# The mixers' opening with its loads reordered, twelve of them issued from ScalarE's queue

## The chip, the cores and the metric

The kernel runs on one core of a Trainium2 chip. The metric is device time in microseconds. TensorE (PE) multiplies, VectorE (DVE), ScalarE (ACT) and GpSimd (POOL) work elementwise, and SyncE (SP) issues transfers. Each engine runs its own list of instructions in order, and the lists meet only at semaphores. A DMA is issued by an engine's list, runs on 16 shared DMA engines, and raises a semaphore when it has landed.

## What is computed

One step of a decoder layer for a prompt of 2048 tokens and a sample group of 8 x 4 tokens, 2080 in all, with 1024 features:

```python
def _layer(x, p, S0, conv_prefix, lw):
    h = _rmsnorm(x, lw['g_mix_pre'])
    proj = h @ lw['w_in']
    q, k, v, r, glr, u, vs = jnp.split(proj, SPLIT_POINTS, axis=-1)
    gate_logit = (glr @ lw['w_gla_gate'] + lw['b_gla_gate'])
    g = jax.nn.log_sigmoid(gate_logit) / GLA_TAU
    ...
    o, S_new = _gla(qh, kh, vh, gh, S0)          # gated linear attention, chunks of 64
    o = _rmsnorm(o, lw['g_gla_out']) * jax.nn.silu(r)
    s_out, v_rows = _sgu(jax.nn.gelu(u), jax.nn.gelu(vs), ...)   # u * (W_s LN(v) + b)
    mix = jnp.concatenate([o, s_out], axis=-1) @ lw['w_out']
    x = x + _rmsnorm(mix, lw['g_mix_post'])
    f, conv_new = _conv_ffn(_rmsnorm(x, lw['g_ffn_pre']), ...)
    x = x + _rmsnorm(f, lw['g_ffn_post'])
    gate = jax.nn.sigmoid(_rmsnorm(x, lw['g_ple_in']) @ lw['w_ple_gate'])
    x = x + _rmsnorm((p @ lw['w_ple']) * gate, lw['g_ple_post'])
```

The gate features glr are 16 columns of the projection (RANK = 16). All is float32.

## The kernel before

The layer runs as phases with a barrier between them: the input projection (phase_in), the mixers with the output projection (phase_mix), the up projection with its convolution, the down projection, and the per-layer embedding. Large products are made of float32 operands split in two: a rounded high half (wh, xh) and the rest (wl, xl). A product is then three: high with high, high with low, low with high.

phase_in goes over the columns of w_in in chunks of 128 (in_chunks). The first eight are v and the SGU's v, in rows of tokens. The other 13 (q and k, r, u, and last the gate features) are made with features on partitions: chunk (L381) takes for each of 5 blocks of 416 tokens 8 x 3 products of 128 x 128 weights with 416 columns (L393). ScalarE copies each block out of PSUM (evacuate, L287), and SP stores it (L167) to the scratch tensor proj_features. The last chunk holds 16 useful columns: cols ends with COL_GLR, and its 128 columns reach over those of u. ScalarE rounds each weight chunk (round_up), VectorE makes its low half (split_w), and GpSimd multiplies it by the gain beforehand (gains).

phase_mix works through 16 tiles of 128 tokens, t = 0 to 15, and then the sample as a 17th. Its steps overlap: in step t TensorE runs mix_front(t) (the gate products of tile t + 1, the turning of tile t's keys, its scores, its SGU position mix), the output projection of tile t - 2 in four pieces (project), the average of squares of tile t - 1, and the state products of tile t (mix_products: make_kv, within_chunk, from_state, mix_crossed, mix_last). In step 2 the first piece of the projection comes ahead of mix_front. The gate products (gate_logits, L803) of tile t need load_first(t): three transfers, q and k (L672), gate features (L673) and the SGU's v (L674). load_second(t) brings v (L683) and r, u (L684). Both alternate between two buffers: load_first(t) from t = 2 waits until tile t - 2's queries, keys and normed v are made.

The output weights come in 8 chunks of 512 KB through 4 buffers (load_w, L690): chunk k from 4 on waits for the split of chunk k - 4 (w_ready, split_w, L1504), after ScalarE has rounded it (round_w, L1166). The residual's rows (load_rest, L698) wait for up.x_summed or, for the first two, for all 8 weight splits, as they share memory with the weight buffers.

Before the loop the SGU's position weights are loaded (spatial_raw), turned by TensorE (L991), copied by VectorE and masked by GpSimd; TensorE sums them (L995, position_sums), and VectorE adds the sums, times the norm's bias, to the position bias (L1644, shifted). The convolution's taps, bias and prefix come as 20 rows (flat, ffn_rows) and are turned by TensorE in step 1 (L1024).

All of phase_mix's transfers are issued by SP, in one written order. At the opening: two for the gate, load_first(0), load_first(1), spatial_raw, four constants, load_second(0), weight chunks 0 to 3, three for the rows, load_second(1), load_first(2), weight chunks 4 to 7, five for the sample, gain_rows, eight copies of spatial_s, load_rest(0), the sample's state, v, and r with u, and then the loop from t = 1 on, which begins with load_first(t + 2) and ends with load_second(t + 1). ScalarE's list begins with a table load (L1193) and the logarithms of tile 0 (soft_logs, first line L1115).

Of the kernel before, what the change touches and what calls it, by code (L numbers as in the profile page):

```python
# [87 lines left out]
def phase_in(nc, rows, xh, xl, w_in, gain, pt_scratch, v_scratch, vs_scratch, ident, consts):  # L88
# [5 lines left out]
    with ctx:  # L94
# [62 lines left out]
        def _(sp):  # L157
# [66 lines left out]
        def _(dve):  # L224
# [48 lines left out]
        def _(act):  # L273
            def round_up(n):
# [4 lines left out]
                slot_free(act, n)  # L279
                nc.scalar.activation(wh[:, slot[n]], raw(n)[:, :, :], ACT.Copy).then_inc(high, 1)  # L280
# [52 lines left out]
            for n in range(wide, n_chunks):  # L333
                func = ACT.Copy if n < wide + 4 or n == n_chunks - 1 else \
                    (ACT.Silu if n < wide + 8 else ACT.Gelu_apprx_tanh)
                for b in range(NBLK):
                    m = first_bank + (n - wide) * NBLK + b
                    evacuate(m, m % BANKS, slice(0, P), TB, func, acc[(m - first_bank) % BANKS])
# [4 lines left out]
        def _(pe):  # L343
# [118 lines left out]
class MixerConsts:  # L462


    def __init__(self, nc, ctx):
        sb = lambda n, s, d=F32: ctx.enter_context(nc.sbuf_tensor(f"mc_{n}", s, d))
        self.average = sb("average", [P, P], F32R)
        self.gate_w = sb("gate_w", [RANK, H * DK])
# [16 lines left out]
class SampleTiles:  # L485


    def __init__(self, nc, ctx):
        sb = lambda n, s: ctx.enter_context(nc.sbuf_tensor(f"sample_{n}", s, F32))
        self.qk, self.ru, self.glr = sb("qk", [P, 4, TS]), sb("ru", [P, 2 * H, TS]), sb("glr", [RANK, TS])  # L490
# [64 lines left out]
def phase_mix(nc, a, pt_scratch, v_scratch, vs_scratch, residual, store, state_out, sample_state_out, vn_out,  # L555
# [4 lines left out]
    with ctx:  # L560
# [22 lines left out]
        glr = two("glr", [RANK, P])  # L583
# [80 lines left out]
        def _(sp):  # L664
            def load_first(t):
# [7 lines left out]
                sp.dma_start(glr[s][:, :], pt_scratch[12 * P:12 * P + RANK, here]).then_inc(a_in[s], 16)  # L673
# [12 lines left out]
            def load_w(k):  # L686
                if k >= 4:

                    sp.wait_ge(w_ready, k - 3)
# [14 lines left out]
            with nc.allow_non_contiguous_dma(reason="a few hundred values, features on partitions"):  # L704
                for out, src in ((m.gate_w[:, :], a["w_gla_gate"][0]),
# [4 lines left out]
                sp.dma_start(spatial_raw[:, :, :], a["w_spatial"][0].rearrange("h t s -> t h s"))\  # L710
                    .then_inc(spatial_in, 16)
                for out, src in ((m.gain_out[:, :], a["g_gla_out"][0].rearrange("(p c) -> p c", c=1)),
                                 (m.ln_gain[:, :], a["g_sgu_ln"][0].rearrange("(h p) -> p h", p=P)),
                                 (m.ln_bias[:, :], a["b_sgu_ln"][0].rearrange("(h p) -> p h", p=P)),
# [2001 lines left out]
```

## Time and profile before

| | us |
|---|---|
| median of 3 runs | 2763.69 (2760.49 to 2766.4) |
| profiled execution | 2763.86 |
| its span | 2762.1 |
| TensorE busy | 2625.0 (95%) |
| VectorE, ScalarE, GpSimd busy | 1045.7, 881.0, 500.7 |
| phase_in, up to | about 529 |
| mixers | about 532 to 907 |

A timeline row gives start, duration, engine, line, operation, out<-in and, in brackets, how long the engine idled before it and what ended the wait. A row of windows gives a stretch, its length, then for each engine busy time and number of instructions, the clock that TensorE was granted (1.00 is 2.4 GHz, 0.50 is 1.2 GHz), the mean busy share of the DMA engines and GB/s. Issues of transfers stand under SPq: their duration is the time that SP's queue took for them, not that of the transfer.

### The profile page before, as it was taken

What the parts mean: (1) busy time and instruction counts of PE and PEld (TensorE: products, weight loads), DVE (VectorE), ACT (ScalarE), POOL (GpSimd) and SP (SyncE); (2) the same over time, 40 slices, a digit from 0 to 9 for tenths busy, and PEclk for the clock granted to TensorE, in tenths of its full rate; (3) what the DMA queues carried; (4) which work ended last, traced back from release to release, by engine and by line L of the source; (5) the groups of instructions that cost most, each with busy time, mean ns of one, the idle gap of its engine ahead of it and who ended that gap; (6) DMA issues with size and microseconds to landing.
All of it is one profiled execution on the core that took longest, in us unless ns stands there. A gap on an engine that the chain in (4) does not pass through costs nothing. (4 is left out here: it accounts for less than half of the span.)

```text
span 2762.1 us, 37024 instructions
## 1 busy us (share of the span) xinstructions
PE 2625.0 (95%) x13752; PEld 2369.2 (86%) x13752; DVE 1045.7 (38%) x1703; ACT 881.0 (32%) x1778; POOL 500.7 (18%) x610
## 2 busy tenths in 40 slices
PE   6999999769999899999999999999699999988998
PEld 5789999657877799999999999999588888866887
DVE  4300000158785643444444444434412243324332
ACT  4411111234454533333333333333321232214332
POOL 2100000126454211111111111110000013221222
PEclk9999999869899999999999999999899999998999
DMA  4211222353343411111111111111644485633221
GB/s 153 94 58 60 73 69 69 106 142 104 104 138 125 152 54 41 57 35 58 37 55 37 55 40 52 40 52 58 203 107 115 124 256 163 198 111 116 85 86 42
DMA packets 271442, 257.16 MB, mean 93 GB/s; under 512 B 16904, under 2 KB 233532, under 8 KB 271324
## 3 DMA queue, kind: packets, MB, share of 16 engines
q1 hardware_dynamic: 271362, 256.12, 30.2%
q8 instruction: 47, 0.77, 0.1%
q14 instruction: 33, 0.27, 0.0%
HBM read 178.81 MB, written 77.26 MB: 93 GB/s over the span
## 5 line engine op out<-in xcount | busy, mean ns | idle before, releaser
L2033 PE MATMUL up_acc<-xh,up_wh 128*128 128x416 f32 x1760 | 619.6, 352 | 0.0
L2033 PE MATMUL up_acc<-xl,up_wh 128*128 128x416 f32 x1760 | 616.5, 350 | 0.0
L2033 PE MATMUL up_acc<-xh,up_wl 128*128 128x416 f32 x1760 | 616.1, 350 | 0.0
L1964 DVE SCALAR_TENSOR_TENSOR up_conv<-up_up,ffn_features,up_conv 128x416 f32<-128x416 f32 (+1 forms) x440 | 283.9, 645 | 570.2 <-ACT up_conv L1886 558.0
L2033 PEld LDWEIGHTS up_acc<-xh,up_wl 128*128 128x128 f32 x1760 | 330.1, 188 | 4.2
L2033 PEld LDWEIGHTS up_acc<-xl,up_wh 128*128 128x128 f32 x1760 | 330.8, 188 | 2.8
L2033 PEld LDWEIGHTS up_acc<-xh,up_wh 128*128 128x128 f32 x1760 | 329.9, 187 | 2.9
L2344 PE MATMUL down_acc<-down_wh,down_sh 128*128 128x512 f32 x748 | 293.3, 392 | 22.3 <-DVE down_sl L2271 22.3
L1880 ACT ACTIVATE up_up<-up_acc 128x416 f32<-128x416 f32 (+1 forms) x220 | 113.0, 514 | 606.6 <-PE up_acc L2033 606.6
L2344 PE MATMUL down_acc<-down_wl,down_sh 128*128 128x512 f32 x748 | 292.6, 391 | 0.0
L2344 PE MATMUL down_acc<-down_wh,down_sl 128*128 128x512 f32 x748 | 292.4, 391 | 0.0
L2344 PEld LDWEIGHTS down_acc<-down_wh,down_sh 128*128 128x128 f32 x748 | 141.4, 189 | 52.6 <-DVE down_sl L2271 22.9
L2271 DVE TENSOR_TENSOR down_sl<-lanes,down_sh 128x2816 fp32r<-128x2816 f32 x34 | 110.6, 3254 | 191.9 <-ACT down_sh L2227 187.2
L1823 POOL COPY tail<-up_up 128x2 f32 (+1 forms) x44 | 22.8, 517 | 821.2 <-ACT up_conv L1886 821.2
L2344 PEld LDWEIGHTS down_acc<-down_wh,down_sl 128*128 128x128 f32 x748 | 141.4, 189 | 29.8
L2344 PEld LDWEIGHTS down_acc<-down_wl,down_sh 128*128 128x128 f32 x748 | 141.5, 189 | 29.1
L232 DVE TENSOR_TENSOR in_wl<-in_raw,in_wh 128x1024 fp32r<-128x1024 f32 x19 | 31.3, 1654 | 337.9 <-ACT in_wh L280 337.9
L287 ACT ACTIVATE in_outs<-in_acc 128x416 f32<-128x416 f32 (+2 forms) x86 | 47.2, 549 | 338.2 <-PE in_acc L393 194.2
L1886 ACT ACTIVATE up_conv<-up_acc,ffn_features 128x416 f32<-128x416 f32 x220 | 154.7, 703 | 0.0
L393 PE MATMUL in_acc<-xh,in_wh 128*128 128x416 f32 x416 | 146.2, 351 | 0.0
L393 PE MATMUL in_acc<-xl,in_wh 128*128 128x416 f32 x416 | 145.7, 350 | 0.0
L393 PE MATMUL in_acc<-xh,in_wl 128*128 128x416 f32 x416 | 145.4, 350 | 0.0
(288 smaller groups left out, 4189.6 us busy)
## 6 DMA issues: line engine op xcount, KB each, us to landing
lanes<-hidden SPq DMA_DIRECT2D x34, 1408.0 KB, 7.5
hidden<-up_conv SPq DMA_DIRECT2D x110, 208.0 KB, 1.9
up_raw<-in_w_up SPq DMA_DIRECT2D x44, 512.0 KB, 3.9
proj_features<-in_outs SPq DMA_DIRECT2D x65, 208.0 KB, 1.9
up_x_area<-in_w_down SPq DMA_DIRECT2D x40, 256.0 KB, 5.3
in_raw<-in_w_in SPq DMA_DIRECT2D x19, 512.0 KB, 4.1
lanes<-x SPq DMA_DIRECT2D x17, 512.0 KB, 4.2
in_x<-in_x_prompt SPq DMA_DIRECT2D x16, 512.0 KB, 3.7
```

What stands on the lines that cost most here:

```text
L232: nc.vector.tensor_tensor(wl[:, slot[n]], raw(n)[:, :, :], wh[:, slot[n]].bitcast(F32), ALU.subtract).then_inc(ready, 1)
L287: nc.scalar.activation(out[bank][rows, 0:width], acc[rows, 0:width], func)\
L393: last = nc.tensor.matmul(acc[bank][:, 0:TB], w[:, s, k, :], x[:, k, b * TB:(b + 1) * TB], start=(k == 0 and p == 0), stop=(k == KC - 1 an ...
L1823: nc.gpsimd.tensor_copy(tail[:, at, 0:2].rearrange("p a c -> p (a c)"), up[NBLK - 1][:, LAST:LAST + 2])
L1880: nc.scalar.activation(up[b][:, 2:2 + prompt], a[:, 0:prompt], ACT.Copy)
L1886: nc.scalar.activation(conv[b][:, :], a[:, 0:TB], ACT.Identity, scale=taps[:, at, 2:3].rearrange("p a c -> p (a c)"), bias=bias[:, at]).th ...
L1964: last = nc.vector.scalar_tensor_tensor(out=out, in0=x(c), in1=out, scalar=taps[:, at, c:c + 1].rearrange("p a c -> p (a c)"), op0=ALU.mul ...
L2033: last = nc.tensor.matmul(acc[b][:, 0:TB], w[kind][:, k, :], x[:, k, b * TB:(b + 1) * TB], start=(k == 0 and p == 0), stop=(k == KC - 1 an ...
L2271: nc.vector.tensor_tensor(sl[s][:, :, :], raw[s][:, :, :], sh[s][:, :, :].bitcast(F32), ALU.subtract).then_inc(split, 1)
L2344: last = nc.tensor.matmul(acc[s][:, :], x[s][:, k, :], ww[:, k, :], start=(k == 0 and p == 0), stop=(k == FC - 1 and p == 2))
```

## The change

Three things. First, the last chunk of phase_in takes only its 16 useful columns: the rounded halves stand in weight columns 0 to 15 and the low halves in columns 16 to 31, so that two passes of products (with xh and xl) give 32 rows of features, whose sum is made later by a gate weight matrix that holds w_gla_gate twice (32 rows). Stores and loads of the gate features are 32 rows.

Second, SP's order in phase_mix: load_second(0), load_second(1), load_first(2) and load_first(3) come directly behind load_first(1); load_second(2) behind the sample's first five loads; load_rest(1) behind load_rest(0); and the rest of the sample's loads go into the loop at t = 3. The loop begins at t = 2.

Third, twelve transfers are issued at the head of ScalarE's list: spatial_raw, four constants, weight chunks 0 to 3 and the three for the rows. Besides, the sums of the position weights go to PSUM bank acc[0] instead of m_acc, and TensorE's wait for shifted moves from the first position mix to the turning of the rows in step 1.

```diff
@@ phase_in @@
                 for b in range(NBLK):
+                    used = 2 * RANK if n == n_chunks - 1 else P
                     store(first_bank + (n - wide) * NBLK + b,
-                          pt_scratch[(n - wide) * P:(n - wide + 1) * P, b * TB:(b + 1) * TB], slice(0, P), TB)
+                          pt_scratch[(n - wide) * P:(n - wide) * P + used, b * TB:(b + 1) * TB], slice(0, used), TB)
...
             def split_w(n):
                 dve.wait_ge(high, n + 1)
+                if n == n_chunks - 1:
+                    nc.vector.tensor_tensor(wh[:, slot[n], :, RANK:2 * RANK], raw(n)[:, :, 0:RANK],
+                                            wh[:, slot[n], :, 0:RANK].bitcast(F32), ALU.subtract).then_inc(ready, 1)
+                    return
...
+                if n == n_chunks - 1:
+                    nc.scalar.activation(wh[:, slot[n], :, 0:RANK], raw(n)[:, :, 0:RANK], ACT.Copy).then_inc(high, 1)
+                    return
                 nc.scalar.activation(wh[:, slot[n]], raw(n)[:, :, :], ACT.Copy).then_inc(high, 1)
...
+                    if known(c) and c == n_chunks - 1 - wide:
+
+                        for k in range(KC):
+                            for p, x in enumerate((xh, xl)):
+                                last = nc.tensor.matmul(acc[bank][0:2 * RANK, 0:TB], wh[:, s, k, 0:2 * RANK],
+                                                        x[:, k, b * TB:(b + 1) * TB],
+                                                        start=(k == 0 and p == 0), stop=(k == KC - 1 and p == 1))
+                        last.then_inc(summed, 1)
+                        continue
@@ phase_mix, SP @@
             def load_w(k):
-                if k >= 4:
-
-                    sp.wait_ge(w_ready, k - 3)
+                sp.wait_ge(w_ready, k - 3)
...
-                for out, src in ((m.gate_w[:, :], a["w_gla_gate"][0]),
+                for out, src in ((m.gate_w[0:RANK, :], a["w_gla_gate"][0]), (m.gate_w[RANK:2 * RANK, :], a["w_gla_gate"][0]),
                                  (m.gate_b[:, :], a["b_gla_gate"][0].rearrange("(c p) -> p c", p=P))):
                     sp.dma_start(out, src).then_inc(gates_in, 16)
                 load_first(0)
                 load_first(1)
-                sp.dma_start(spatial_raw[:, :, :], a["w_spatial"][0].rearrange("h t s -> t h s"))\
-                    .then_inc(spatial_in, 16)
...
             load_second(0)
-            for k in range(4):
-                load_w(k)
-            at = 0
-            for rows in ffn_rows:
-                sp.dma_start(flat[at:at + rows.shape[0], :], rows).then_inc(rows_in, 16)
-                at += rows.shape[0]
             load_second(1)
             load_first(2)
+            load_first(3)
             for k in range(4, KC):
                 load_w(k)
...
+            load_second(2)
             sp.wait_ge(rows_turned, n_cols)
             sp.dma_start(gain_rows[:, :], a["g_mix_post"][0].partition_broadcast(P)).then_inc(gain_in, 16)
-            sp.wait_ge(spatial_cut, 1)
-            sp.wait_ge(diag_zeroed, 1)
...
             load_rest(0)
+            load_rest(1)
+
+            def load_sample_rest():
...
-            for t in range(1, LAST + 1):
+            for t in range(2, LAST + 1):
                 if mixes(t + 2):
                     load_first(t + 2)
+                if t == 3:
+                    load_sample_rest()
...
@@ phase_mix, TensorE @@
                 pe.wait_ge(v_normed, t * 4 + 4)
-                if t == 0:
-                    pe.wait_ge(shifted, 1)
...
-            nc.tensor.matmul(m_acc[:, :], state[1][:, 0, :], m.spatial[:, :, :].rearrange("p h t -> p (h t)"),
+            nc.tensor.matmul(acc[0][:, :], state[1][:, 0, :], m.spatial[:, :, :].rearrange("p h t -> p (h t)"),
...
                 if t == 1:
+                    pe.wait_ge(shifted, 1)
                     pe.wait_ge(rows_in, 16 * len(ffn_rows))
@@ phase_mix, ScalarE @@
+            with nc.allow_non_contiguous_dma(reason="a few hundred values, features on partitions"):
+                nc.scalar.dma_start(spatial_raw[:, :, :], a["w_spatial"][0].rearrange("h t s -> t h s"))\
+                    .then_inc(spatial_in, 16)
+                for out, src in ((m.gain_out[:, :], a["g_gla_out"][0].rearrange("(p c) -> p c", c=1)),
+                                 (m.ln_gain[:, :], a["g_sgu_ln"][0].rearrange("(h p) -> p h", p=P)),
+                                 (m.ln_bias[:, :], a["b_sgu_ln"][0].rearrange("(h p) -> p h", p=P)),
+                                 (m.spatial_b[:, :, :], a["b_spatial"][0].partition_broadcast(P))):
+                    nc.scalar.dma_start(out, src).then_inc(loaded, 16)
+            for k in range(4):
+                nc.scalar.dma_start(wraw[k][:, :], a["w_out"][0][k * P:(k + 1) * P, :]).then_inc(w_in[k], 16)
+            at = 0
+            for rows in ffn_rows:
+                nc.scalar.dma_start(flat[at:at + rows.shape[0], :], rows).then_inc(rows_in, 16)
+                at += rows.shape[0]
```

## Rows read from the trace of the kernel before

**Rows 1.** The page, TensorE: busy time, share of the span, instructions.

```profile
PE 2625.0 (95%) x13752; PEld 2369.2 (86%) x13752; DVE 1045.7 (38%) x1703; ACT 881.0 (32%) x1778; POOL 500.7 (18%) x610
```

**Rows 2.** Windows: stretch, length, busy time by engine, granted clock, DMA share, GB/s.

```profile
500.00:520.00 20.00, 20.00 (x108) 19.79 (x107) 0.00 (x0) 2.46 (x5) 0.00 (x0) 1.00 0.12 43
...
540.00:560.00 20.00, 12.09 (x79) 8.49 (x80) 14.60 (x48) 9.77 (x22) 8.33 (x10) 0.50 0.98 244
...
580.00:600.00 20.00, 0.99 (x3) 0.27 (x1) 7.95 (x13) 6.20 (x12) 5.56 (x4) 0.59 0.78 198
...
620.00:640.00 20.00, 20.00 (x168) 15.87 (x165) 16.88 (x43) 11.16 (x34) 10.69 (x11) 1.00 0.25 84
```

**Rows 3.** Timeline of TensorE in the opening of the mixers.

```profile
538.12 1.19 PE L803 MATMUL mix_zt_acc<-mix_glr,mc_gate_w 16*128 16x128 f32 x4 [9.50 <-DMA mix_vs<-proj_vs]
...
555.37 1.13 PE L862 MATMUL mix_ks_acc<-mix_v,mix_k_tok 64*64 64x128 f32 x16 [0.52 <-DVE mix_scores L1423]
...
561.88 1.22 PE L803 MATMUL mix_zt_acc<-mix_glr,mc_gate_w 16*128 16x128 f32 x4 [1.02 <-DMA mix_vs<-proj_vs]
...
580.36 0.63 PE L911 MATMUL mix_out_acc<-mix_wh,mix_sl 128*128 128x512 f32 x1
601.25 1.22 PE L803 MATMUL mix_zt_acc<-mix_glr,mc_gate_w 16*128 16x128 f32 x4 [20.25 <-DMA mix_vs<-proj_vs]
...
606.38 0.63 PE L911 MATMUL mix_out_acc<-mix_wh,mix_sh 128*128 128x512 f32 x1
```

**Rows 4.** Timeline of SP's queue: issues of transfers.

```profile
539.91 3.24 SPq L690 DMA_DIRECT2D mix_wraw<-in_w_out  x4
...
549.73 2.86 SPq L673 DMA_DIRECT2D mix_glr<-proj_features  x1
...
568.69 10.67 SPq L690 DMA_DIRECT2D mix_wraw<-in_w_out  x4
...
589.18 0.36 SPq L698 DMA_DIRECT2D mix_res<-in_x_prompt  x1
...
596.91 0.42 SPq L674 DMA_DIRECT2D mix_vs<-proj_vs  x1
```

**Rows 5.** Timeline of VectorE, 554 to 604 us.

```profile
554.40 0.41 DVE L1402 SCALAR_TENSOR_TENSOR mix_q_state<-mix_qk,mix_e_cum 128x256 f32<-128x256 f32 x1
...
584.53 4.62 DVE L1504 TENSOR_TENSOR mix_wl<-mix_wraw,mix_wh 128x1024 fp32r<-128x1024 f32 x4
603.79 0.50 DVE L1423 COPY_PREDICATED mix_scores<-mc_causal,mix_ks_acc 128x128 f32<-128x128 int32 x2 [14.64 <-PE mix_ks_acc L827]
```

**Rows 6.** Windows again: the DMA engines while the opening loads run.

```profile
534.00:540.00 6.00, 1.19 (x4) 0.92 (x4) 1.11 (x8) 0.59 (x2) 1.15 (x6) 0.50 0.93 222
540.00:544.00 4.00, 2.26 (x9) 1.67 (x9) 1.55 (x6) 1.28 (x4) 0.72 (x2) 0.50 0.73 213
544.00:559.00 15.00, 8.98 (x66) 6.14 (x66) 12.94 (x43) 8.48 (x18) 7.61 (x9) 0.50 1.08 260
559.00:568.00 9.00, 7.82 (x64) 6.43 (x62) 2.97 (x12) 4.11 (x12) 1.59 (x2) 0.51 0.06 20
```

**Rows 7.** Timeline of GpSimd: tile 2's last key, tile 1's squares.

```profile
582.39 0.91 POOL L1279 TENSOR_TENSOR mix_k_end<-mix_qk,mix_e_end 128x256 f32<-128x256 f32 x1
587.43 2.85 POOL L1261 TENSOR_TENSOR mix_square_l<-mix_square,mix_square_h 128x512 fp32r<-128x512 f32 x1 [4.12 <-ACT mix_square_h L1091]
```

**Rows 8.** Windows of 2 us: the granted clock at two places.

```profile
572.00:574.00 2.00, 1.78 (x16) 1.43 (x14) 1.28 (x4) 0.03 (x1) 0.00 (x0) 0.50 0.04 14
...
608.00:610.00 2.00, 2.00 (x8) 1.57 (x7) 1.97 (x4) 0.12 (x2) 1.92 (x3) 0.81 0.00 0
```

**Rows 9.** Timeline of ScalarE at the mixers' start.

```profile
532.24 1.28 ACT L1193 ACT_TABLE_LOAD   x1 [3.06 <-PEq L413]
539.41 0.62 ACT L1115 ACTIVATE mix_z<-mix_zt_acc,mc_gate_b 128x128 f32<-128x128 f32 x2 [5.89 <-PE mix_zt_acc L803]
```

**Rows 10.** Timeline of TensorE's weight loads: the second gate products.

```profile
540.15 0.92 PEld L803 LDWEIGHTS mix_zt_acc<-mix_glr,mc_gate_w 16*128 16x128 f32 x4 [1.14 <-DMA mix_vs<-proj_vs]
```

More of the change, by code:

```diff
@@ L467, in __init__ @@
         self.average = sb("average", [P, P], F32R)
-        self.gate_w = sb("gate_w", [RANK, H * DK])
+        self.gate_w = sb("gate_w", [2 * RANK, H * DK])
         self.gate_b = sb("gate_b", [P, 2])
@@ L582, in phase_mix @@
         qk, vs, v, ru, vn = up.qk, up.vs, up.v, up.ru, up.vn
-        glr = two("glr", [RANK, P])
+        glr = two("glr", [2 * RANK, P])
         q_state, q_in, k_in, k_end = up.q_state, up.q_in, up.k_in, up.k_end
@@ L733, in _ @@
                 sp.dma_start(out, src).then_inc(s_loaded, 16)
+            load_second(2)
             sp.wait_ge(rows_turned, n_cols)
             sp.dma_start(gain_rows[:, :], a["g_mix_post"][0].partition_broadcast(P)).then_inc(gain_in, 16)
-            sp.wait_ge(spatial_cut, 1)
-            sp.wait_ge(diag_zeroed, 1)
-            for q in range(SEQS):
-                sp.dma_start(m.spatial_s[SL * q:SL * q + SL, :, SL * q:SL * q + SL], m.spatial[0:SL, :, 0:SL])\
-                    .then_inc(diag_in, 16)
-            load_rest(0)
-            for f in range(2):
-                sp.dma_start(x.state[head_rows(f)].rearrange("p b q e -> p (b q) e"), by_half(a["state_gla"][0])[f])\
-                    .then_inc(s_state_in, 16)
-            sp.wait_ge(s_v_zeroed, 1)
-            for f in range(2):
-                sp.dma_start(x.v[64 * f:64 * f + TS, :], v_scratch[tokens, :]).then_inc(s_v_in, 16)
-            sp.dma_start(x.ru[:, :, :], pt_view[:, 4:12, tokens]).then_inc(s_ru_in, 16)
-            for t in range(1, LAST + 1):
+            load_rest(0)
+            load_rest(1)
+            def load_sample_rest():
+                sp.wait_ge(spatial_cut, 1)
+                sp.wait_ge(diag_zeroed, 1)
+                for q in range(SEQS):
+                    sp.dma_start(m.spatial_s[SL * q:SL * q + SL, :, SL * q:SL * q + SL], m.spatial[0:SL, :, 0:SL])\
+                        .then_inc(diag_in, 16)
+                for f in range(2):
+                    sp.dma_start(x.state[head_rows(f)].rearrange("p b q e -> p (b q) e"), by_half(a["state_gla"][0])[f])\
+                        .then_inc(s_state_in, 16)
+                sp.wait_ge(s_v_zeroed, 1)
+                for f in range(2):
+                    sp.dma_start(x.v[64 * f:64 * f + TS, :], v_scratch[tokens, :]).then_inc(s_v_in, 16)
+                sp.dma_start(x.ru[:, :, :], pt_view[:, 4:12, tokens]).then_inc(s_ru_in, 16)
+            for t in range(2, LAST + 1):
                 if mixes(t + 2):
                     load_first(t + 2)
+                if t == 3:
+                    load_sample_rest()
                 if projects(t - 3):
@@ L760, in _ @@
                                      x.state[head_rows(f)].rearrange("p b q e -> p (b q) e")).then_inc(s_stored, 16)
-                if t >= 2 and projects(t - 1):
+                if 2 <= t - 1 and projects(t - 1):
                     load_rest(t - 1)
@@ L1193, in _ @@
             act.preload_act_table_set("natural_log_exp_and_others")
-            act.wait_ge(gates_in, 32)
+            act.wait_ge(gates_in, 48)
             soft_logs(0)
@@ L1643, in _ @@
             for h in range(HS):
-                last = nc.vector.scalar_tensor_tensor(out=m.spatial_b[:, h, :], in0=m_acc[:, h * P:(h + 1) * P],
+                last = nc.vector.scalar_tensor_tensor(out=m.spatial_b[:, h, :], in0=acc[0][:, h * P:(h + 1) * P],
                                                       scalar=m.ln_bias[:, h:h + 1], in1=m.spatial_b[:, h, :],
```

16 lines of the change are left out of this document (6 added, 10 removed).

## The prediction

> **What bounds the kernel now.** I read the page first, then the windows across the stretch that the diff touches, then the timeline of each engine there. TensorE is busy for 95% of the span [rows 1], so the time is TensorE's work plus the few gaps in it. The windows show where gaps are [rows 2]: 500 to 520 us is full, 540 to 560 is part full at half the clock, and 580 to 600 holds 0.99 us of TensorE work in 20 us. So two kinds of saving count at full value: work taken from a full stretch, and a shorter gap in the opening of the mixers.
>
> The timeline of TensorE names the gaps [rows 3]. The first product of the mixers starts at 538.12 after 9.50 us of idle, released by the last load of tile 0, so the input projection ended at 528.6; the gate products of tile 2 wait 1.02 us for their load at 561.88; those of tile 3 start at 601.25 after 20.25 us of idle, also for a load. I call them the first, the small and the big gap.
>
> Why is tile 3 late? The queue of SP answers [rows 4]. load_first(3) is three transfers, and it stands in the loop behind the loads of the weight chunks 4 to 7, the sample's loads, the eight copies of spatial_s, load_rest(0) and the state. The queue is held by the weight chunks from 568.69 to 579.36 and at 589.18 by the residual, which waits for the last weight split. Tile 3's third transfer is therefore issued at 596.91, although its buffers came free long before: its waits are for tile 1's keys, normed v and queries, and the last of them, VectorE's queries, end at 554.40 + 0.41 = 554.8 [rows 5].
>
> **The change part by part.**
> (1) The last chunk of the projection (gate features, 16 columns of use). Before: 5 blocks x 8 x 3 = 120 products. After: 5 x 8 x 2 = 80, with high and low halves side by side as 32 weight columns. A full 20 us holds 107 to 108 products [rows 2], 0.187 us each. The moving operand stays 416 columns wide, so I keep the pitch: 40 x 0.187 = 7.5 us off a stretch without a gap. Bounds: the narrower weight load might let the pitch fall by a few per cent (80 x 0.01 = 0.8 more), or it might leave the pitch and halve the clock (a rival below). The evacuation (one pass of ScalarE per block, against 16 x 0.187 = 3.0 us of products) stays hidden, as do GpSimd's gain, the smaller rounding and the smaller split, which run during chunk 19. The last store has a quarter of the bytes; I count nothing for it. Part (1): -7.5 us.
>
> (2) load_first(3) moved ahead of the weights. It can now be issued at 554.8. The DMA engines are saturated until about 559 and nearly idle from there to 568 [rows 6], so it lands near 560, and TensorE wants it at 580.8, behind the nine products of which the last starts at 580.36 [rows 3]. That gap goes. What is late next? Turning tile 2's keys needs k_end, ready at 582.39 + 0.91 = 583.3 [rows 7], because VectorE does log_decays(2) only after three weight splits. The position mix needs v_norm(2), done when VectorE goes on to the weight splits at 584.53 [rows 5]. Then average_squares(1) needs split_squares(1), which GpSimd ends at 587.43 + 2.85 = 590.28 [rows 7], behind ScalarE's rounding of the weight chunks. So the projection of tile 0 goes on not at 606.38 [rows 3] but, after four averages of 0.2 to 0.3 us, at about 591.4: 15.0 us earlier. VectorE says the same: its last weight split ends at 584.53 + 4.62 = 589.15, and mask(2) then follows in place of 603.79 [rows 5]: 14.6. The ends: 15.4 if VectorE's wait for the position mix closes up too, 13 if the clock comes up later than it does now. The mean granted clock of 608 to 610 is 0.81 [rows 8], a rise from 0.50 to 1.00 at about 608.8, 2.4 us after the projection goes on at 606.38. Beginning at 591.4 it should rise as soon, but the stretch before is thinner; each of the 15 products costs 0.2 us more at 1.2 than at 2.4 GHz (512 columns), 2 us for ten. I take -14.5.
>
> The queue's other moved items. Of SP's list, load_second(2) is issued at about 582 instead of behind tile 3's load at 596.91, before make_kv(2) wants it at about 597; load_rest(1) and load_first(4) come near 590. The thirteen transfers of the sample's rest (at some 0.4 to 0.8 us each, as their like in [rows 4], up to 10 us of SP's time) go to step 3, behind load_first(5), where SP then waits for the first finished tile in any case; their users come in steps 4 to 6, some 20 us a step. These cost nothing; if that cover went, they would cost their 10 us once. The w_ready wait of load_w is unchanged in effect.
>
> (3) The small gap. load_first(2) was issued from 549.26 with a queue so full that the 8 KB of the gate features took 2.86 us to issue [rows 4]. Four weight chunks and the convolution rows no longer stand before it on SP's queue. It should land before 560.9: -1.0 us, between 0 and -1.0.
>
> (4) The shifted wait moves from the first position mix to the turning of the rows, and the sums go to another PSUM bank. A wait of TensorE may go there, but the next product, make_kv(0) at 555.37, is released by VectorE's mask(0) [rows 3], and VectorE is in unbroken work. Nothing.
>
> (5) Twelve issues on ScalarE. They stand before its table load. The table load started at 532.24 and took 1.28, and the first z started at 539.41 [rows 9]: 5.9 us of slack. On SP the four weight chunks among the twelve took 3.24 us together [rows 4], and the other eight about 0.5 each: 7.2 us. No row shows an issue from ScalarE. At SP's pitch the table load ends at 532.3 + 7.2 + 1.3 = 540.8, 1.4 us late for z; at 0.45 us each, the shortest common issue, 532.3 + 5.4 + 1.3 = 539.0, not late. A second cost lies in the transfers. Load 1 (tile 1) was already what released the second gate products: the weight load at 540.15 waited for it [rows 10]. Now spatial_raw and the constants move beside the loads of tiles 0 and 1 rather than behind them, and one more small load (the second half of gate_w, 0.4 us) stands ahead of both on SP. Spatial_raw is 256 KB, at the 0.22 MB/us of 534 to 540 [rows 6] 1.2 us, and the thousand elements of four bytes cost something like that again. Both lateness terms act on the same moment, the second gate products, behind which the turning of spatial and then VectorE's whole chain stand; so they do not add. I take +2.0 us, from 0 (all hidden) to +5.
>
> The Trainium skill has a rule against this part: "DMA: Bandwidth & Descriptors", section "Issuing engines are not separate DMA queues", says that issuing from several engines saves only the sequencer's time, as all run on the same 16 DMA engines. By it ScalarE's help brings at best the 7.2 us of SP's issuing, of which nothing lies on the path. The rows agree in so far as TensorE's first and second gate products wait for landings while the DMA engines are 93% busy [rows 6]; my sum gives the second queue no gain either.
>
> **Sum.** -7.5 - 14.5 - 1.0 + 2.0 = -21.0 us. The profiled execution took 2763.86 us around a span of 2762.1 us (1.8 us outside it), and it lies 0.2 us from the median 2763.69. So the span becomes 2741.1 and the time 2742.9 us, -0.76%. From the ends: with the opening free, 15.4 for the gap and the pitch gain, -24.7 (2739); with +5 for the opening, -13 and no small gap, -15.5 (2748). After the opening the mixers keep TensorE full, in 620 to 640 for 20 of 20 us [rows 2], so the shift passes to the end; later clock dips may differ by a us or two. Range 2738 to 2750.
>
> **Rivals.**
> (a) The two queues share the engines by turns and tiles 0 and 1 get half the rate. The rates of 534 to 540 and 540 to 544 [rows 6] give 1.33 and 0.85 MB. Tiles 0 and 1 are 1.06 MB; if they get every second byte they need 2.1 MB, to about 543.6 instead of 540.1: +3.5 us; if the 4 KB rows of the weights take more than a fair share, +8 and more. Time 2744 to 2752. For it: the engines are 93% busy from 534 on. Against: on ScalarE's list the weights come only behind five other loads. Chance of a result above 2750 by this: 0.10. In the skill the same page, section "Queues, rings and completion order", has each DMA engine go round between the queues that have work, packet by packet; no row of this kernel shows two busy queues.
> (b) The clock. If 32 weight columns make TensorE look idle, the last chunk runs at 1.2 GHz: 80 x 0.187 = 15 us more at most. The rows show such a thing with small products: at 572 to 574 the engine is busy for 1.78 of 2 us and the granted clock is 0.50 [rows 8]. Here the 416 moving columns stay. Time 2750 to 2758, chance 0.04.
> (c) ScalarE is held by its own full queue, as SP was for 2.86 us at 549.73. It has 3 MB to hand over before its table load. If its sequencer were held until the transfers of the opening are nearly through (about 554 to 559, the end of saturation), z would come at 556 to 561 instead of 539.4, which is +16 to +21: 2757 to 2762; the point from which the kernel is slower than before is a hold of 23 us, past 562. Only if the DMA engines also drained slower than before would that come. Chance 0.05 in all, 0.02 of it slower (2770).
> (d) The big gap only changes its releaser: load_first(3) lands in time, but load_second(2) behind it, or the four weight chunks, are late by as much as 15 us. The weight chunks landed in time in the present order and have only two more transfers beside them. Time 2755 to 2758, chance 0.03.
>
> **Chances.** Forecast (2738 to 2750) 0.78, (a) beyond 2750 0.10, (b) 0.04, (c) 0.05, (d) 0.03. About 0.2% (5.5 us) is what can be told from no change. Faster by more: 0.95; within: 0.03; slower: 0.02.
>
> **What the next profile would show.** (1) L393's last chunk with 80 products over 15.0 us, clock 1.00. (2) The gate products of tile 3 directly behind the first nine products of the output projection, then waits for GpSimd (keys, then squares) of some 5 us together in place of 20.25. (3) No wait of TensorE for a load at tile 2. (4) mask(0) still the releaser of make_kv(0). (5) ScalarE's table load at about 538 to 540, the second gate products 1 to 3 us later after the phase's start than the 8.0 us of now. I am wrong if the table load comes past 545, if the second gate products wait much longer for their load, or if the clock in the last chunk is 0.50.

## The result and the profile after

| | before | after |
|---|---|---|
| median of the runs shown, us | 2764.5 (6 runs, 2760.49 to 2766.4) | 2752.32 (6 runs, 2749.06 to 2755.01) |
| profiled execution: time, span, us | 2763.86, 2762.1 | 2755.01, 2753.3 |

The ratio of the medians is 0.9957 [0.9944, 0.9970]: the kernel is 12.2 us faster. The forecast was 21.0 us, with a range that ended at 2750, so the direction held and the size didn't. The page of after, TensorE's line and the queues (packets, MB, share of 16 engines):

```profile
PE 2616.4 (95%) x13712; PEld 2353.5 (85%) x13712; DVE 1045.2 (38%) x1703; ACT 880.0 (32%) x1778; POOL 502.4 (18%) x610
...
q1 hardware_dynamic: 268698, 252.39, 29.8%
q10 hardware_dynamic: 2488, 3.08, 0.4%
```

TensorE's work fell by 8.6 us [rows 1], of which the 40 products that left are 7.5. There is a new queue, q10, which is ScalarE's: 2488 packets with 3.08 MB for the whole execution. It looks harmless.

The windows of after show where to look (columns as in [rows 2]):

```profile
500.00:520.00 20.00, 20.00 (x109) 14.02 (x108) 0.00 (x0) 3.07 (x6) 0.00 (x0) 1.00 0.10 32
...
533.00:537.00 4.00, 1.19 (x4) 0.92 (x4) 0.87 (x4) 1.87 (x5) 0.00 (x0) 0.50 1.04 401
537.00:541.00 4.00, 0.00 (x0) 0.00 (x0) 0.00 (x0) 0.00 (x0) 0.00 (x0) 0.50 1.22 180
541.00:545.00 4.00, 0.00 (x0) 0.00 (x0) 0.00 (x0) 0.00 (x0) 0.00 (x0) 0.50 0.90 102
```

The projection's last stretch is as full as before, at full clock. But from 537 to 545 no compute engine does anything at all, while the DMA engines are busy throughout. TensorE's timeline of after (start, length, operation, idle time before it and its releaser) says which loads are missing:

```profile
521.12 0.35 PE L404 MATMUL in_turn<-xl,in_wh 128*32 128x416 f32 x1
533.25 1.19 PE L814 MATMUL mix_zt_acc<-mix_glr,mc_gate_w 32*128 32x128 f32 x4 [11.78 <-DMA mix_vs<-proj_vs]
546.61 1.22 PE L814 MATMUL mix_zt_acc<-mix_glr,mc_gate_w 32*128 32x128 f32 x4 [12.17 <-DMA mix_vs<-proj_vs]
...
561.83 1.13 PE L871 MATMUL mix_ks_acc<-mix_v,mix_k_tok 64*64 64x128 f32 x16 [3.03 <-DVE mix_scores L1448]
567.26 1.22 PE L814 MATMUL mix_zt_acc<-mix_glr,mc_gate_w 32*128 32x128 f32 x4
...
588.74 0.44 PE L825 MATMUL mix_zt_acc<-ident,mix_k_end 128*128 128x128 f32 x2 [1.46 <-POOL mix_k_end L1304]
...
590.05 1.86 PE L849 MATMUL mix_m_acc<-mc_spatial,mix_vn 128*128 128x128 f32 x8 [0.48 <-DVE mix_vn L1438]
...
595.72 0.58 PE L857 MATMUL mix_o_acc<-mix_square_h,mc_average 128*128 128x256 f32 x1 [3.81 <-POOL mix_square_l L1286]
...
596.74 0.63 PE L920 MATMUL mix_out_acc<-mix_wh,mix_sh 128*128 128x512 f32 x1
```

I call S the start of the issue of the mixers' first load: 532.23 in before, 524.73 in after. The first gate products come at S + 5.9 in before (538.12) and at S + 8.5 in after. The second come at S + 21.9 in after, released by tile 1's load of the SGU's v, whose transfer has the row `mix_vs`. In before they come at S + 8.0, by this row:

```profile
540.18 1.19 PE L803 MATMUL mix_zt_acc<-mix_glr,mc_gate_w 16*128 16x128 f32 x4 [0.87 <-ACT mix_z L1115]
```

That is +13.9 us. Against that the big gap of 20.25 us [rows 3] has become three short ones of 1.46, 0.48 and 3.81 us, and the small gap of 1.02 us isn't there (567.26 waits for nothing).

The sum over one profiled execution each, up to the product with which the projection of tile 0 goes on (606.38 before, 596.74 after, -9.64): S -7.50, second gate products +13.93, and from those to the projection 66.20 before and 50.13 after, -16.07. Two more us come later, at the clock:

```profile
640.00:700.00 60.00, 56.36 (x391) 47.06 (x394) 44.53 (x107) 26.49 (x68) 33.99 (x40) 0.87 0.41 127
700.00:760.00 60.00, 59.04 (x445) 46.85 (x442) 47.86 (x116) 26.34 (x70) 30.85 (x33) 0.94 0.27 85
```

```profile
640.00:700.00 60.00, 59.92 (x437) 48.97 (x437) 43.46 (x102) 23.79 (x60) 27.90 (x32) 0.89 0.38 120
700.00:760.00 60.00, 59.03 (x462) 47.18 (x461) 53.12 (x133) 32.59 (x87) 35.62 (x41) 1.00 0.38 120
```

The first fence is before, the second after: granted clock 0.87 and 0.94 against 0.89 and 1.00. The phase that follows the mixers starts at 915.42 in before and 903.59 in after, 11.8 us earlier. The rest of the program, which the change doesn't touch, took 1846.7 us in before's profiled execution and 1849.7 in after's; in the profiled executions of the ten experiments below it took 1846.1 to 1849.3. So the spans differ by 8.8 us where the medians differ by 12.2, and below I compare executions at the phase's start and kernels by their medians.

### The profile page after: what moved, and what is told of

Same layout as the page of the kernel before. It is cut to its first block and busy times, and to the rows that moved or that the text cites. A ratio compares the mean times of both kernels' runs of the same rounds, so it can differ in the third digit from the quotient of the medians.

```text
span 2753.3 us, 36945 instructions
## 1 busy us (share of the span) xinstructions
PE 2616.4 (95%) x13712; PEld 2353.5 (85%) x13712; DVE 1045.2 (38%) x1703; ACT 880.0 (32%) x1778; POOL 502.4 (18%) x610
## 3 DMA queue, kind: packets, MB, share of 16 engines
q10 hardware_dynamic: 2488, 3.08, 0.4%
## 5 line engine op out<-in xcount | busy, mean ns | idle before, releaser
L295 ACT ACTIVATE in_outs<-in_acc 128x416 f32<-128x416 f32 (+3 forms) x86 | 47.2, 549 | 333.9 <-PE in_acc L411 179.0
L411 PE MATMUL in_acc<-xh,in_wh 128*128 128x416 f32 x384 | 135.0, 352 | 0.0
L411 PE MATMUL in_acc<-xl,in_wh 128*128 128x416 f32 x384 | 134.5, 350 | 0.0
L411 PE MATMUL in_acc<-xh,in_wl 128*128 128x416 f32 x384 | 134.2, 350 | 0.0
```

The lines of the kernel that those rows point to most:

```text
L295: nc.scalar.activation(out[bank][rows, 0:width], acc[rows, 0:width], func)\
L411: last = nc.tensor.matmul(acc[bank][:, 0:TB], w[:, s, k, :], x[:, k, b * TB:(b + 1) * TB], start=(k == 0 and p == 0), stop=(k == KC - 1 an ...
```

## The experiments

The question was: what holds tile 1's load for 18.0 us after its issue, where in before it was 4.1? **Theory:** the twelve transfers of ScalarE's queue, above all the four weight chunks with their rows of 4 KB, compete with tiles 0 and 1, whose q and k have rows of 512 B (the SGU's v has 2 KB); the two queues are served packet by packet, so bytes are shared about 8 to 1. **Rivals:** the convolution rows (three transfers onto 20 partitions, 22 KB on each) fill the DMA engines; the new order on SP alone does it; ScalarE's own queue holds ScalarE. Diffs are against after unless said otherwise.

Seven of the ten in one table, to be read with what follows (times in us; "2nd" is the start of the second gate products; "landing" the time from issue to landing of tile 1's `mix_vs`; "next phase" the start of the phase behind the mixers; the last two columns are the medians with their ratio to before; e2, an earlier form of e5 with one transfer per chunk, has no result).

| kernel | S | 2nd - S | landing | next phase | median | ratio |
|---|---|---|---|---|---|---|
| before | 532.23 | 7.95 | 4.1 | 915.42 | 2764.5 | |
| after | 524.73 | 21.88 | 18.0 | 903.59 | 2752.32 | 0.9957 [0.9944, 0.9970] |
| e1_all_on_sp | 525.00 | 8.10 | 4.2 | 889.87 | 2739.53 | 0.9908 [0.9892, 0.9925] |
| e3_rows_on_sp | 523.97 | 15.28 | 11.4 | 898.28 | 2746.65 | 0.9932 [0.9916, 0.9949] |
| e6_w_on_sp | 524.35 | 17.27 | 13.4 | 897.07 | 2746.71 | 0.9941 [0.9922, 0.9961] |
| e4_held_back | 524.23 | 10.24 | 5.8 | 890.00 | 2741.82 | 0.9920 [0.9904, 0.9937] |
| e5_w_512b | 525.38 | 20.08 | 7.6 | 904.09 | 2752.67 | 0.9958 [0.9944, 0.9972] |
| e10_w_2kb | 523.54 | 13.21 | 9.3 | 892.27 | 2741.41 | 0.9921 [0.9904, 0.9939] |
| e9_gates_from_act | 524.30 | 7.85 | 4.6 | 888.44 | 2737.83 | 0.9901 [0.9885, 0.9918] |

**e1: all twelve back on SP**, spatial_raw and constants behind the first loads of tiles 0 and 1, weights and rows behind load_second(0), the rest of the change as it is.

```diff
-            for k in range(4):
-                nc.scalar.dma_start(wraw[k][:, :], a["w_out"][0][k * P:(k + 1) * P, :]).then_inc(w_in[k], 16)
...
             load_second(0)
+            for k in range(4):
+                sp.dma_start(wraw[k][:, :], a["w_out"][0][k * P:(k + 1) * P, :]).then_inc(w_in[k], 16)
```

> The changed kernel with the twelve transfers back on SP's queue in their old order (load_first(0), load_first(1), spatial_raw, constants, load_second(0), weight chunks 0 to 3, rows, load_second(1), load_first(2)), load_first(3) still early. S is the start of the mixers. Theory (the second queue takes the DMA engines from tile 1's loads): the second gate products come at S + 8.4 instead of S + 21.9, so 13 us less than the changed kernel, 2739 us, and the gain over the kernel before is near the 23 us that the other parts were forecast to give. Rival (SP's new order, with load_second(1) ahead, makes the wait): not distinguished from this alone, as that order goes back too. Rival (the new load_first(3) or the 32-row gate loads are at fault): no change, 2752.

Measured: 2739.53, 24.4 us under before and 12.8 under after (medians). TensorE's timeline:

```profile
533.10 1.22 PE L827 MATMUL mix_zt_acc<-mix_glr,mc_gate_w 32*128 32x128 f32 x4 [0.94 <-DMA mix_vs<-proj_vs]
```

The second gate products wait 0.94 us in place of 12.17, at S + 8.1. What costs 13 us is having the twelve on the second queue while the tiles load. SP's own order isn't tested by e1, which changes it too (load_second(1) is again behind the weights); e4 keeps after's order. The forecast's terms without (5) sum to -23.0, against -24.4 here.

**e3 and e6: which of the twelve?** e3 puts only the three convolution rows back on SP; e6 only the four weight chunks.

```diff
 # e3
-            for rows in ffn_rows:
-                nc.scalar.dma_start(flat[at:at + rows.shape[0], :], rows).then_inc(rows_in, 16)
...
             load_second(0)
+            for rows in ffn_rows:
+                sp.dma_start(flat[at:at + rows.shape[0], :], rows).then_inc(rows_in, 16)
```

```diff
 # e6
-                nc.scalar.dma_start(wraw[k][:, :], a["w_out"][0][k * P:(k + 1) * P, :]).then_inc(w_in[k], 16)
...
             load_second(0)
+            for k in range(4):
+                sp.dma_start(wraw[k][:, :], a["w_out"][0][k * P:(k + 1) * P, :]).then_inc(w_in[k], 16)
```

> The changed kernel with the three transfers of the convolution rows taken from ScalarE's queue and put behind load_second(0) on SP's; the four weight chunks stay on ScalarE's. Theory (turns by packet against the weight chunks): tile 1's loads get through when the 2 MB of weights are drained, at about S + 13, so the second gate products at S + 13 to S + 16; time 2744 to 2747. Rival (the rows alone hold the engines): S + 9, 2740. Rival (weights alone are at fault and the rows nothing): S + 20 and more, 2751.

> The changed kernel with weight chunks 0 to 3 back on SP's queue behind load_second(0), the convolution rows and the constants left on ScalarE's. It tells what the rows alone do. From the run with the rows moved (S + 15.3) the rows were worth 6.6 of the 13.9 us. If weights and rows add, the second gate products come at S + 14.6. If the rows only hurt because the weights had kept tile 1's loads waiting until the rows came, S + 9 to S + 11.

Measured: each of the two also leaves the other five transfers on ScalarE's queue. The second gate products come at S + 8.1 with none of the twelve there (e1), at S + 10.2 with the five alone beside the tiles (e4, below), at S + 15.3 with the five and the weights (e3), and at S + 17.3 with the five and the rows (e6). So the five cost 2.1 us, the weights 5.0 more and the rows 7.0 more, 14.2 together, where all twelve cost 13.8: the parts add up as nearly as single traces can say (e1's kernel a second time, e11, gave S + 8.7). Neither the theory nor the rival is the whole cause. For e6 I had expected S + 14.6 at most, since I had left the five out of the sum. The packets per queue in 533 to 537 us show two different kinds of harm; first after, then e6:

```profile
q10 hardware_dynamic: 383, 1.41, 87.8%
q1 hardware_dynamic: 389, 0.20, 16.5%
```

```profile
DMA packets 401, 0.34 MB, mean 84 GB/s; under 512 B 30, under 2 KB 373, under 8 KB 396
...
q1 hardware_dynamic: 380, 0.22, 68.3%
q10 hardware_dynamic: 21, 0.11, 23.2%
```

In after both queues put through the same number of packets, 389 and 383, but those of the tiles (q1) have 0.51 KB each and those of the weights (q10) 3.7 KB: 0.20 MB against 1.41. That is the theory. In e6 ScalarE's queue moves only 21 packets. Five of them are larger than 8 KB (401 less 396): rows of the convolution, 22 KB in one piece, which hold nearly all of the 0.11 MB and take up to 3.0 us each (0.232 x 16 x 4 us / 5). Beside them SP's queue gets no further than beside the weights: its packets took 0.115 us each (0.683 x 64 / 380), where those of after took 0.027 (0.165 x 64 / 389), at 0.58 and 0.51 KB.

After has both kinds, one behind the other. Its packets in 537 to 541, then in 541 to 545:

```profile
DMA packets 227, 0.72 MB, mean 180 GB/s; under 512 B 46, under 2 KB 123, under 8 KB 210
```

```profile
DMA packets 254, 0.41 MB, mean 102 GB/s; under 512 B 37, under 2 KB 102, under 8 KB 251
```

Packets of over 8 KB are 17 and 3, the 20 rows, and none before 537 from 529 on. So up to 537 tile 1 shares with the weights, at 401 GB/s in all; then the rows come, and what is left of tile 1 goes through beside them at 180 and 102 GB/s. These are the 8 us in which no compute engine works. The rows are as slow on SP's queue alone: in e3, from 541 to 545, 216 packets with nine of over 8 KB moved 96 GB/s. There TensorE no longer waited for tile 1. What makes the DMA engines slow beside the rows isn't shown.

The Trainium skill, "DMA: Bandwidth & Descriptors", section "Queues, rings and completion order", says that an engine goes round between the queues that have work, taking packets in turn; the equal counts of 389 and 383 agree with it, and the bytes there went by the size of the packets.

**e4: the same queue, later.** Weights and rows stay on ScalarE, but it issues them only when tile 1's loads have landed.

```diff
+            act.wait_ge(a_in[1], 48)
             for k in range(4):
                 nc.scalar.dma_start(wraw[k][:, :], a["w_out"][0][k * P:(k + 1) * P, :]).then_inc(w_in[k], 16)
```

(with the rows, behind soft_logs(0).)

> The changed kernel, but the weight chunks 0 to 3 and the rows are issued by ScalarE only after tile 0's logarithms and after tile 1's loads have landed; spatial_raw and the constants stay at its head. SP's order is that of the changed kernel. Theory: the second gate products at S + 9 to S + 10, so 12 us less than the changed kernel, 2740 to 2741, if the weights then still arrive before ScalarE rounds them (S + 20.7 in the kernel before). Rival (SP's new order is at fault): gate products still later than S + 15. Rival (spatial_raw and the constants beside tile 1's loads cost as much): S + 12 or later.

Measured: 2741.82; the second gate products at S + 10.2. Of the 13.8 us, 11.6 are gone with all seven transfers still on the second queue and SP's order that of after. So it is neither the queue nor SP's order that costs, but what is in the queue while tiles 0 and 1 load. The other five transfers remain beside the tiles, and 2.1 us of lateness against e1 with them (1.5 against e11).

**e5 and e10: one size.** The weights stay where they are, and only their pieces change: 512 B in e5, 2 KB in e10. Each of the four transfers becomes two.

```diff
 # e10
             for k in range(4):
-                nc.scalar.dma_start(wraw[k][:, :], a["w_out"][0][k * P:(k + 1) * P, :]).then_inc(w_in[k], 16)
+                for half in range(2):
+                    cols = slice(512 * half, 512 * half + 512)
+                    nc.scalar.dma_start(wraw[k][:, cols], a["w_out"][0][k * P:(k + 1) * P, cols]).then_inc(w_in[k], 16)
```

```diff
 # e5, each of the two takes every second 512 B of the row
+                for half in range(2):
+                    nc.scalar.dma_start(wraw[k][:, :].rearrange("p (b a c) -> p b a c", b=4, a=2)[:, :, half, :],
...
```

> The changed kernel, each of the four weight chunks on ScalarE's queue copied in pieces of 512 bytes in place of 4 KB (two transfers per chunk, every second piece each): the same bytes, eight times the packets. Theory (the engines take turns between the queues packet by packet): equal pieces give tiles 0 and 1 about half of the bytes; the second gate products come at S + 13 to S + 17 (S is the mixers' start) instead of S + 21.9, time 2743 to 2748. Rival (the engines share by bytes, and the wait comes from the amount on the second queue): no earlier than S + 21, 2752 or more, as four more issues and more packets only add.

> The changed kernel with each weight chunk on ScalarE's queue in two transfers of 2 KB pieces. Theory (turns by packet): the landing of tile 1's last load, 18.0 us with 4 KB pieces and 7.6 with 512 B, comes to 10 to 14 us; ScalarE's queue, which held ScalarE for 12.3 us over the 512 B pieces, takes about 5 us for these, so ScalarE isn't the bound; second gate products at S + 13 to S + 17, time 2743 to 2748. Rival (not the packets' size but the number of transfers or the order decides): landing again near 18 us, 2752.

The landing rows of `mix_vs` (transfers in 524 to 531 us, KB each, median us to landing; of the two, tile 1's), first after, then e10, then e5:

```profile
mix_vs<-proj_vs SPq DMA_DIRECT2D x2, 256.0 KB, 18.0
```

```profile
mix_vs<-proj_vs SPq DMA_DIRECT2D x2, 256.0 KB, 9.3
```

```profile
mix_vs<-proj_vs SPq DMA_DIRECT2D x2, 256.0 KB, 7.6
```

The smaller the pieces beside it, the earlier the load lands, with the same bytes in the same place of the queue: 18.0, 9.3, 7.6 us. But a part of the 18.0 is the rows', and e3, without them, has 11.4 with pieces of 4 KB. The smaller pieces help twice: tile 1 gets a larger share of the bytes, and it is through before the rows come. In e10 it has landed at 536.7, and of the packets in 533 to 537 none is over 8 KB; the rows' first come in 537 to 541. The packet counts of e10 (533 to 537) and of e5 (537 to 541) stay equal, while the split of the bytes moves from 7 to 1 to 1.5 to 1 and to 0.75 to 1:

```profile
q10 hardware_dynamic: 502, 0.91, 63.2%
q1 hardware_dynamic: 499, 0.60, 43.5%
```

```profile
q1 hardware_dynamic: 1044, 0.69, 65.6%
q10 hardware_dynamic: 1045, 0.52, 52.8%
```

e10 gives back 10.9 us of after's median (2741.41), by the size of the weights' pieces with both effects behind it; its landing of 9.3 us was a little under what I expected. Its second gate products are still 5.1 us later after S than e1's, and average_squares(1), the last wait of the big gap, starts 3.3 us later (585.85 against 582.55). That the medians lie only 1.9 us apart (2741.41, 2739.53) isn't explained by these; from average_squares(1) to the next phase one execution takes 306.4 us and another 310.0, so 3 us of a single trace can be that. e5 gives back nothing (2752.67), although its load lands earlier still, and ScalarE's timeline with one row of TensorE's says why:

```profile
528.04 12.31 ACTq L1091 DMA_DIRECT2D mix_wraw<-in_w_out  x8
543.39 1.28 ACT L1222 ACT_TABLE_LOAD   x1 [20.73 <-issue]
```

```profile
545.46 1.19 PE L814 MATMUL mix_zt_acc<-mix_glr,mc_gate_w 32*128 32x128 f32 x4 [10.22 <-ACT mix_z L1144]
```

Its eight weight issues took 12.31 us, where e10's eight took 5.38; the table load came at 543.39 in place of 531.67, and the second gate products now wait 10.22 us for ScalarE's z in place of a load. That is rival (c) of the prediction, made by the smaller pieces; that ScalarE waited for room in its queue fits, but no row names what it waited for. The second gate products are still 1.1 us earlier than in after (545.46 against 546.61); TensorE then loses 2.0 us in the turning of the rows (4.88 us against 2.91), through which its granted clock is 0.50 in e5 and rises to 1.00 in after. In e10 the table load came at 532.94, and the second gate products still wait for their load, 3.54 us.

**e7 and e8: the other two parts by themselves**, on before. e7 issues load_first(3) ahead of the weights and changes nothing else; e8 is the last chunk alone, with its 32 columns and the second copy of gate_w.

```diff
 # e7, against before
             load_second(1)
             load_first(2)
+            load_first(3)
...
-                if mixes(t + 2):
+                if t >= 2 and mixes(t + 2):
                     load_first(t + 2)
```

```diff
 # e8, against before: the projection's functions of after, and
-                for out, src in ((m.gate_w[:, :], a["w_gla_gate"][0]),
+                for out, src in ((m.gate_w[0:RANK, :], a["w_gla_gate"][0]), (m.gate_w[RANK:2 * RANK, :], a["w_gla_gate"][0]),
...
-                             (x.glr[:, :], pt_scratch[12 * P:12 * P + RANK, tokens]),
+                             (x.glr[:, :], pt_scratch[12 * P:12 * P + 2 * RANK, tokens]),
```

> The kernel before with load_first(3) alone moved, directly behind load_first(2). Theory (the prediction's term for the big gap): 14.5 us less, 2749.5 us. The gate products of tile 3 directly behind the projection's first nine products, the projection going on 15 us earlier. Rival (something else takes the gap's place, such as load_second(2), still issued in the loop): 5 to 10 us less, with TensorE waiting for it in make_kv(2).

> The kernel before with only the last chunk of the input projection narrowed to 32 columns (80 products instead of 120) and what goes with it (gate features in 32 rows). Theory: 7.5 us less, 2756.5 us, and the mixers' opening as before, later by the 0.4 us of the one added small load. Rival (a narrower last chunk brings the clock down sooner or leaves the barrier as late): 5 us less or fewer.

Measured: e8 2753.94, ratio 0.9965 [0.9953, 0.9978], that is 10.5 us with an interval from 6 to 13; its profiled execution has S at 524.48, 7.75 us earlier. e7 2757.08, 0.9976 [0.9965, 0.9986]: 7.3 us only, where load_first(3) was to bring 14.5. TensorE's timeline of e7:

```profile
603.55 1.13 PE L863 MATMUL mix_ks_acc<-mix_v,mix_k_tok 64*64 64x128 f32 x16 [5.17 <-DMA mix_ru<-proj_features]
```

The first products of make_kv(2) wait 5.17 us for `mix_ru`, which is load_second(2): in e7 it still stands in the loop. The gap keeps a part under another releaser, as in rival (d). Up to the averages of squares the term came out nearly as forecast: they start at 592.08 in e7 and at 605.38 in before, 13.3 us earlier. The 14.5 us belong to the moves of load_first(3) and load_second(2) together.

**e9 and e11: the version that beats both.** e11 is e1 again, on the chip of e9. e9 is e1 with only the three small gate loads (33 KB in all), which stood first on SP, issued from ScalarE.

```diff
 # e9, against e1
-                    sp.dma_start(out, src).then_inc(gates_in, 16)
+                    nc.scalar.dma_start(out, src).then_inc(gates_in, 16)
```

> The run with all twelve on SP (S + 8.1 for the second gate products, 2739.5 us), but the three small loads for the gate (w_gla_gate twice, b_gla_gate; 33 KB) issued by ScalarE, so that SP begins with load_first(0). Theory (a small load on the second queue costs few packets and frees 1.3 us of SP's issue time on the path): second gate products at S + 6.8 to S + 7.5, time 1 us less than its sibling, 2738.5. Rival (the 4-byte packets beside tile 0's loads cost what the issue saves): S + 8 to S + 9, no difference.

> All twelve on SP's queue, as before in this study, beside its sibling with the gate's loads from ScalarE: 2739.5 us again, within 1.5.

Measured: e9 2737.83, 0.9901 [0.9885, 0.9918], 26.9 us under before; e11 2740.57, 0.9912 [0.9896, 0.9929], second gate products at S + 8.7, next phase at 892.34 (e1: 889.87). The difference of 2.7 us between e9 and e11 lies inside the intervals; that e9 is no slower is shown, that it is faster isn't. In e9 the tiles' loads go out about 1.4 us earlier after S, but the first gate products wait for the gate's bias:

```profile
530.07 1.22 PE L824 MATMUL mix_zt_acc<-mix_glr,mc_gate_w 32*128 32x128 f32 x4 [9.03 <-DMA mc_gate_b<-in_b_gla_gate]
```

## Why the prediction was right and where it was wrong

**(1) The last chunk: right.** 80 products start from 506.25 to 521.12, 0.188 us apart, at clock 1.00; S 7.50 us earlier for a forecast of 7.5. Rival (b), the clock falling there, didn't occur.

**(2) The big gap: right in size, incomplete in its cause.** From the second gate products to the projection 16.07 us less, which is 1.0 of the small gap and 15.0 of this one (forecast 14.5, ends 13 and 15.4). What is late next was named as keys, position mix, squares: the three waits are 1.46, 0.48 and 3.81 us, 5.8 together for "some 5". But I costed load_second(2)'s move at nothing, and e7 shows that without it the gap keeps 5.17 us.

**(3) and (4): right.** No wait at tile 2's gate products (567.26); mask(0) still releases make_kv(0) (561.83, a wait of 3.03 us for VectorE in place of 0.52 [rows 3]). The longer wait costs nothing: before waited 2.46 us for shifted ahead of its first position mix, and from the second gate products to make_kv(0) it is 15.2 us in both.

**(5) The twelve issues: wrong, and the whole miss.** The step that failed is the second cost, "1.2 us, and the thousand elements of four bytes cost something like that again", with its value of +2.0 and its end of +5: it measured +13.9. The first cost, ScalarE's time, came out well. ScalarE's timeline of after:

```profile
527.38 2.72 ACTq L1090 DMA_DIRECT2D mix_wraw<-in_w_out  x4
531.67 1.28 ACT L1218 ACT_TABLE_LOAD   x1 [9.65 <-issue]
534.54 0.62 ACT L1140 ACTIVATE mix_z<-mix_zt_acc,mc_gate_b 128x128 f32<-128x128 f32 x2 [1.59 <-PE mix_zt_acc L814]
```

The table load starts 6.9 us after S, where I had 7.2 us of issuing, and z waits only for the first gate products. What I counted for the transfers were only the first five of the list, and for these the size was right: e4 measures 2.1 us for them. The weights and the rows stood in the sum at nothing, and they measured 5.0 and 7.0 by themselves (e3 and e6 against e4) and 11.6 together. "On ScalarE's list the weights come only behind five other loads" stood against rival (a), and that was the error: five short issues hold the weights back by a few us only, less than the tiles' loads need. SP's timeline of after shows tile 1's `mix_vs` going out after the first weights:

```profile
528.56 0.65 SPq L692 DMA_DIRECT2D mix_vs<-proj_vs  x1
```

The weights are issued from 527.38 to 530.10, tile 1's `mix_vs` at 528.56. In 533 to 537 the two queues are served packet for packet. Rival (a) had this in its second version, "if the 4 KB rows of the weights take more than a fair share, +8 and more", at a chance of 0.10 beyond 2750. Its mechanism is shown for the weights (e3, e5, e10 and the packet counts), at 5.0 us of the 13.8. The larger part, 7.0 us, is the rows', which no rival had. One reading was incomplete besides: [rows 10] put before's second gate products down to tile 1's load, but the product's own row names ScalarE's z (0.87), which stands behind the first gate products. The two are 2.06 us apart in before and in e4, so what delays tile 0 moves that moment as well.

The Trainium skill's rule in the prediction ("DMA: Bandwidth & Descriptors", "Issuing engines are not separate DMA queues") gave the second issuer at best SP's issue time. The runs agree that there is no more to gain: e9, with three small issues from ScalarE, is 2.7 us under e11 by the medians, within the intervals, and e1, with none, is 12.8 us faster than after.

**The sum.** Forecast -7.5 - 14.5 - 1.0 + 2.0 = -21.0; measured -7.5 - 15.0 - 1.0 + 13.9 = -9.6 at the projection, and 2.2 us more by the better clock of 640 to 760, which I hadn't in the sum. Those 2.2 us can't be put down to the change: from average_squares(1) to the next phase before took 310.0 us and after 307.9, but one and the same kernel took 307.3 in one execution (e1) and 310.0 in another (e11). Why the clock there varies between executions stays open. The same stretch answers a part of e8, whose median is 10.5 us under before's where S moved by 7.75: its trace has the next phase 9.5 us earlier, made of 7.75, 2.4 in this stretch (307.6) and 0.7 lost in the opening. The median's interval, 6 to 13, holds all of these.

## What to carry to other kernels

Before a load is given to a second queue, list what the first queue has in flight at that moment and compare the packet sizes: here the queues took turns by packets, so a load with rows of 512 B got an eighth of the bytes beside one with rows of 4 KB, and landed late even though it was issued in time. Look as well for transfers with a few very long rows: twenty of 22 KB brought everything in flight from 401 down to 102 GB/s while they lasted. Keep what is needed first alone on the DMA engines; large, late-needed transfers go behind it on the same queue, or, on another, behind a wait for its landing (e4). If they must run beside it, cut them into smaller pieces, and look at how long the issuing engine is then held (5.38 us at 2 KB, 12.31 us at 512 B).

## What the runs showed of the hardware that I had not expected

- Two busy queues put through equal counts of packets while these had 0.5 to 4 KB, whatever the size: 389 and 383, 499 and 502, 1044 and 1045 in 4 us. Beside rows of 22 KB the counts weren't equal (380 and 21 in e6).
- Twenty rows of 22 KB onto 20 partitions took up to 3.0 us each and slowed all traffic beside them: 84 GB/s in e6 (533 to 537), where the engines were 91% busy (0.683 + 0.232), and a neighbour's packet of 0.6 KB took 0.115 us in place of 0.027. On one queue it was the same (e3, 96 GB/s).
- With 2 KB pieces beside it the neighbour's load landed in 9.3 us, where 4 KB pieces gave 11.4 (e3), and 18.0 with the rows behind them (after): what ended before the rows came was spared them.
- Issuing can cost an engine much of its compute time: eight issues of 512 B pieces held ScalarE for 12.31 us (1.5 us each), eight of 2 KB pieces for 5.38 and four of 4 KB rows for 2.72 (0.7 each).
